# Down projections of both feed-forward parts: three token tiles side by side, slab by slab, where two were

## The chip, the cores and the metric

The program runs on the 8 cores of one Trainium2 chip. Each core takes one of the eight prompts (2048 tokens) and 16 of the 128 sample tokens, and the cores exchange nothing. The metric is the device time in microseconds (us) of the slowest core. Engines are named as the profile names them: PE is TensorE's matmul, PEld its weight load, DVE VectorE, ACT ScalarE, POOL GpSimd, SP SyncE.

## What is computed

Two layers. Each has a mixer (layer 0 a chunked spatial-gating unit, layer 1 gated linear attention), then a SwiGLU feed-forward part, every one with an RMS norm ahead and one behind:

```python
def swiglu(x, w13, w2):
    a, b = jnp.split(x @ w13, 2, axis=-1)
    return (jax.nn.silu(a) * b) @ w2
...
        x = x + rms_norm(m, norm_g[i, 1])
        h = rms_norm(x, norm_g[i, 2])
        x = x + rms_norm(swiglu(h, ffn_w13[i], ffn_w2[i]), norm_g[i, 3])
```

The model width is 1024, the inner width 2816 (22 blocks of 128). The change is in `@ w2`, the down projection, of both layers.

## The kernel before

Each engine has a program of its own, written out by hand in Python (`prog_pe`, `prog_act`, `prog_dve`, `prog_pool`, `prog_sp`), and each executes strictly in that order; they meet in semaphores. `e.wait_ge(...)` ahead of an instruction holds back that instruction and all behind it on its engine.

Tokens are worked on in tiles of 128 (0 to 15) and one tile of samples, `S = 16`. Stages have numbers in the names: 5 is the down projection of layer 0 with the norm after it and the norm ahead of layer 1's mixer; 8 is the down projection of layer 1, after which only the output is stored. The order of tiles on PE is `ROWS = [0, 1, 2, 16] + list(range(3, 16))`.

A down projection's tile is 22 matmuls of 512 columns into one PSUM bank and 22 into the next (`out_tile`, lines 567 and 573; the sample tile is line 561). Its weights `w2` come as six slabs in `slotk` (five of 4 blocks, the last of 2), loaded by POOL's DMA queue late in the feed-forward's inner part, when their places come free. `w2_tile` does one whole tile. `w2_first` (matmuls on line 750) does the first tiles together: for each slab, wait for its landing (`slab`), then that slab's matmuls for each of the tiles.

PSUM banks are handed out by `take`: it waits for the instructions that empty the bank's last contents. They come from rings:

```python
BANKS = {3: [[4, 5], [0, 1], [2, 3]], 5: [[0, 1], [2, 3], [4, 5]], 8: [[4, 5], [0, 1], [2, 3]],
         "f0": [[0, 1], [2, 3], [4, 5], [6, 7]], "f1": [[4, 5], [6, 7], [0, 1], [2, 3]]}
```

The last twelve units of the inner part (`f_unit`, lines 619 and 623) go round the rings f0 and f1, so the tenth, eleventh and twelfth of them use banks 2-3, 4-5 and 6-7 in layer 0, and 6-7, 0-1 and 2-3 in layer 1. A unit's first bank is freed by ACT's silu (line 1161), its second by DVE's product (line 1421).

After a tile of stage 5 is complete on PE, this chain runs: ACT squares and sums it (`sq_out`, line 1068), DVE adds epsilon (1433), POOL takes the power (2078), DVE scales and adds the residual (1421, 1446), ACT sums squares again (`sq_in`, 1082), DVE (1456) and POOL (2078), ACT writes the normed tile into `hb` (`hbc`, line 1089). Then PE transposes `hb` (`norm_t`, line 395, 8 matmuls). For tile 0 the transposes stand by themselves ahead of the sample tile; for later ones `between` puts the transposes of tile t-2 between the halves of tile t (those of tile 1 into tile 3). In stage 8 the chain ends with the residual added (1446), which also frees the tile's banks, and there are no transposes.

Of the kernel before, what the change touches and what calls it, by code (L numbers as in the profile page):

```python
# [24 lines left out]
ROWS = [0, 1, 2, 16] + list(range(3, 16))  # L25
# [101 lines left out]
def build_program():  # L127
# [157 lines left out]
    def ps(b, n=512, np_=128, off=0, p0=0):  # L285
        return psum[p0:p0 + np_, b * 512 + off:b * 512 + off + n]
# [10 lines left out]
    def slotk(i):  # L297
        return slotsk[PLACE[i]]
# [4 lines left out]
    def fcols(t):  # L303

        return slice(t * 128, t * 128 + 128) if t < 8 else slice(HALF + (t - 8) * 128, HALF + (t - 8) * 128 + 128)
# [7 lines left out]
    with contextlib.ExitStack() as es:  # L313
# [38 lines left out]
        def take(e, key, banks, frees):  # L352

            before = []
            for b in banks:
                before += [x for x in held.get(b, ()) if x not in before]
                held[b] = frees
            for s, k in before:
                e.wait_ge(*s.at(k))
            bank[key] = banks[0]  # L360
            return banks[0]

        def nxt(name, groups):
            i = ring.get(name, 0)
            ring[name] = i + 1
            return groups[i % len(groups)]
# [15 lines left out]
        def prog_pe(e):  # L382
            last = {}

            def slab(i):
                if i < 2:
                    e.wait_ge(*landed_quarter[i].at(i))
                e.wait_ge(*landed_slab[PLACE[i]].at(i))
# [9 lines left out]
            def norm_t(s_, t, banks):  # L398
                if t == S:
                    transposes(("n", s_, S), lambda kc: hbS[:, kc * 128:(kc + 1) * 128], 2,  # L400
                               [(a_hb, (s_, S))], [(v_ev, (s_, S))], banks)
                else:
                    h = hb[t % 2]
                    transposes(("n", s_, t), lambda kc: h[:, kc * 128:(kc + 1) * 128], 8,
                               [(a_hb, (s_, t))], [(v_ev, (s_, t))], banks)
# [149 lines left out]
            def out_tile(s_, t, act, wts, nk, banks, mid=None):  # L555

                if t == S:
                    b = take(e, ("m", s_, t), banks[0:1], [(v_x, (s_, t))])
                    for k in range(nk):
                        for j in range(4):  # L560
                            x = e.matmul(ps(b, 256, 32, 0, 32 * j), act(k), wts(k)[:, 256 * j:256 * j + 256],
                                         start=k == 0, stop=k == nk - 1)
                    x.then_inc(*mm.up(("m", s_, t)))
                    return
                b = take(e, ("m", s_, t), banks, [(v_x, (s_, t))])
                for k in range(nk):
                    x = e.matmul(ps(b), act(k), wts(k)[:, 0:512], start=k == 0, stop=k == nk - 1)  # L567
                if (s_, t) == (8, 15):
                    x.then_inc(*mm.up(("m", 8, "first")))
                if mid is not None:  # L570
                    mid()
                for k in range(nk):
                    x = e.matmul(ps(b + 1), act(k), wts(k)[:, 512:1024], start=k == 0, stop=k == nk - 1)  # L573
                x.then_inc(*mm.up(("m", s_, t)))
# [3 lines left out]
            def s_chain(s_, step, banks):  # L578
                if step == 0:

                    bank["ss", s_, "out"] = bank["m", s_, S]
                    e.wait_ge(*a_sq.at((s_, S, "out")))
                    e.matmul(ps(bank["m", s_, S], 1, off=256), Ssel[:, :], st(S, 0), start=True,
                             stop=True).then_inc(*mm.up(("ss", s_, "out")))
                elif step == 1:
                    ssum(s_, "in", 3, 1, banks, a_sq.at((s_, S, "in")))
                else:
                    norm_t(s_, S, banks)
# [106 lines left out]
            def w2_need(li, t):  # L695
                if t == S:
                    e.wait_ge(*p_c.at(("gS2", li)))
                else:
                    e.wait_ge(*v_mul.at(("f", li, NFF - 1, group_of(t))))

            def w2_tile(li, s_, t, mid):
                base = F2 if li == 0 else F4
                w2_need(li, t)
                out_tile(s_, t, lambda k: gS2[:, k, :] if t == S else gh[:, k, fcols(t)],
                         lambda k: slotk(base + k // 4)[:, k % 4, :], NFF,
                         [7] if t == S else nxt(s_, BANKS[s_]), mid)
# [31 lines left out]

            def w2_first(li, s_):
                base = F2 if li == 0 else F4  # L740
                for t in (0, 1):
                    w2_need(li, t)
                    take(e, ("m", s_, t), nxt(s_, BANKS[s_]), [(v_x, (s_, t))])
                for kg in range(6):
                    slab(base + kg)
                    for t in (0, 1):
                        b = bank["m", s_, t]
                        for hf in range(2):
                            for k in range(4 * kg, min(4 * kg + 4, NFF)):
                                x = e.matmul(ps(b + hf), gh[:, k, fcols(t)],  # L750
                                             slotk(base + kg)[:, k % 4, 512 * hf:512 * hf + 512], start=k == 0,
                                             stop=k == NFF - 1)
                        if kg == 5:
                            x.then_inc(*mm.up(("m", s_, t)))

            w2_first(0, 5)
            w2_tile(0, 5, 2, None)
            norm_t(5, 0, [6])
            for t in ROWS[3:-3]:
                w2_tile(0, 5, t, lambda t=t: between(5, t))  # L760
# [285 lines left out]
            for i in range(12, 23):  # L1046
                f_unit(1, *hu[i], nxt("f1", BANKS["f1"]))
                if i == 19:
                    mm.table["pair", 1, 0] = mm.n
            f_inner(1, lambda: f_unit(1, *hu[23], nxt("f1", BANKS["f1"])))  # L1050
            w2_first(1, 8)
            for t in ROWS[2:]:
                w2_tile(1, 8, t, (lambda: s_chain(8, 0, [7])) if t == 4 else None)


# [1474 lines left out]
        for prog in (prog_sp, prog_pool, prog_dve, prog_act, prog_pe):  # L2530
            if prog is prog_dve:
                prog_pe(dry)
                for s in sigs:
                    if s in (mm, tr):
                        s.n = 0
                held.clear()
                ring.clear()
            prog(dry)
# [8 lines left out]
        block.vector(prog_dve)  # L2547
        block.scalar(prog_act)
        block.tensor(prog_pe)
    return nc  # L2550

# [33 lines left out]
```

## Time and profile before

| | |
|---|---|
| median of 3 runs | 1610.32 us (1609.84 to 1610.52) |
| profiled execution | 1610.01 us, span of its slowest core 1608.5 us |
| spans of the 8 cores | 1603.6 to 1608.5 us |
| PE busy | 1565.6 us, 97% of the span |
| DVE, ACT, POOL busy | 886.9, 629.9, 394.1 us |
| granted PE clock, core 0 | 0.994 of full on the mean |

The span is from a core's first to its last instruction; the time has the start and end around it, 1.5 us here. PE's share is what it was occupied; what holds the kernel is read from the waits and from the stretch around a stage.

### The profile page before, as it was taken

To read this page: it belongs to the slowest core of one execution; us is meant where nothing else is said; L and a number is where in the kernel's file an instruction comes from. 1 tells how busy PE (TensorE), PEld (TensorE's weight loads), DVE (VectorE), ACT (ScalarE), POOL (GpSimd) and SP (SyncE) were. 2 spreads that over 40 slices of the span, in tenths; PEclk is the share of its full clock that TensorE was granted. 3 is DMA by queue.
4 is the path that set the end of the run, shared out by engine and by line. 5 is a ranking of instruction groups with operands and counts; after the bars stand their busy time and mean duration, and the time that the engine had idled before them with its cause. 6 is when DMAs were issued, how large, how long until landed. Compare 5 with 4: busy or idle time off the path is not lost.

```text
span 1608.5 us, 32050 instructions; the slowest of 8 cores (1603.6 to 1608.5 us)
## 1 busy us (share of the span) xinstructions
PE 1565.6 (97%) x10247; PEld 918.5 (57%) x10356; DVE 886.9 (55%) x1649; ACT 629.9 (39%) x1242; POOL 394.1 (24%) x441
## 2 busy tenths in 40 slices
PE   7999999999999999999989999998999999999998
PEld 5544665545666666554435666665666666664443
DVE  3787755556866665144424666667667666632232
ACT  4433332444344444133335565655433444420111
POOL 2214200111063550211112222234210645310000
PEclk9999999999999999999999999999999999999999
DMA  8883820334342440974395233338244423266222
GB/s 212 161 126 55 132 67 5 132 140 126 49 54 28 53 53 2 169 162 119 117 170 123 91 106 110 118 115 182 69 96 53 54 37 44 27 110 141 105 107 105
DMA packets 114691, 157.94 MB, mean 98 GB/s; under 512 B 7938, under 2 KB 82980, under 8 KB 114532
## 3 DMA queue, kind: packets, MB, share of 16 engines
q0 software_dynamic: 69536, 55.94, 25.4%
q1 hardware_dynamic: 44848, 99.89, 19.0%
q8 instruction: 92, 1.51, 0.4%
q14 instruction: 67, 0.55, 0.1%
q10 hardware_dynamic: 148, 0.05, 0.0%
HBM read 168.09 MB, written 43.71 MB: 132 GB/s over the span
## 4 chain that ended last, share of the span: by engine, by line
PE 87%; DMA 3%; issue 3%; DVE 3%; ACT 2%; POOL 1%; DVEq 0%; ACTq 0%; POOLq 0%
PE ps L629 26%; PE ps L573 10%; PE ps L567 10%; PE ps L527 7%; PE ps L813 7%; PE ps L433 6%; PE ps L799 4%; PE ps L619 3%; PE ps L623 3%; DMA slotk<-ffn_w 2%; PE ps L395 2%; PE ps L750 2%; PE ps L719 1%; PE ps L533 1%; DVE ps L1421 1%
## 5 line engine op out<-in xcount | busy, mean ns | idle before, releaser
L2078 POOL TENSOR_TENSOR stat<-stat,mhalf 128x1 f32<-128x1 f32 (+1 forms) x170 | 104.4, 620 | 734.3 <-DVE stat L1433 351.0
L629 PE MATMUL ps<-hsum,raw 128*128 128x344 bf16 x1632 | 273.9, 309 | 0.7
L629 PEld LDWEIGHTS ps<-hsum,raw 128*128 128x128 bf16 x1632 | 158.5, 98 | 82.4 <-issue 5.6
L1421 DVE TENSOR_TENSOR gh<-gh,ps 128x344 bf16<-128x344 bf16 x264 | 126.2, 510 | 112.1 <-PE ps L623 54.8
L1433 DVE TENSOR_SCALAR stat<-stat 128x1 f32<-128x1 f32 x63 | 9.6, 152 | 259.8 <-ACT hb L1068 243.4
L629 PE MATMUL ps<-hT,wsum 128*128 128x344 bf16 x816 | 152.2, 309 | 0.2
L1068 ACT ACTIVATE hb<-ps 128x1024 bf16<-128x1024 f32 x60 | 61.2, 1020 | 201.5 <-PE ps L573 162.6
L567 PE MATMUL ps<-slotk,gh 128*128 128x512 bf16 x539 | 121.9, 379 | 0.8 <-issue 0.3
L527 PE MATMUL ps<-hT,slot 128*128 128x512 bf16 (+2 forms) x625 | 120.7, 337 | 1.9 <-DVE vg L1572 1.0
L813 PE MATMUL ps<-slot,hT 128*128 128x512 bf16 x488 | 116.1, 384 | 6.4 <-issue 2.8
L573 PE MATMUL ps<-slotk,gh 128*128 128x512 bf16 x536 | 121.4, 379 | 0.7
L433 PE MATMUL ps<-slotk,hT 128*128 128x512 bf16 x453 | 101.9, 379 | 0.6
L629 PEld LDWEIGHTS ps<-hT,wsum 128*128 128x128 bf16 x816 | 73.8, 97 | 48.1 <-issue 18.3
L1421 DVE TENSOR_TENSOR hT<-ps,vecs 128x1024 bf16<-128x1024 bf16 (+2 forms) x76 | 80.0, 1062 | 36.0 <-PE ps L395 35.9
L2035 POOL DMA_DIRECT2D raw<-ffn_w x44 | 39.4, 899 | 238.4 <-PE ps L629 202.9
L567 PEld LDWEIGHTS ps<-slotk,gh 128*128 128x128 bf16 x550 | 53.6, 98 | 64.9 <-issue 0.4
L573 PEld LDWEIGHTS ps<-slotk,gh 128*128 128x128 bf16 x550 | 53.5, 98 | 62.3
L1421 DVE TENSOR_TENSOR ps<-ps,m5s 128x344 f32<-128x344 f32 x102 | 53.5, 525 | 59.0 <-ACT m5s L1168 58.3
L813 PEld LDWEIGHTS ps<-slot,hT 128*128 128x128 bf16 x512 | 49.3, 99 | 59.1 <-issue 9.8
L527 PEld LDWEIGHTS ps<-hT,slot 128*128 128x128 bf16 x640 | 59.2, 98 | 38.3 <-issue 1.4
L619 PE MATMUL ps<-hT,raw 128*128 128x344 bf16 x480 | 79.8, 309 | 0.4 <-issue 0.3
L623 PE MATMUL ps<-hT,raw 128*128 128x344 bf16 x480 | 79.8, 309 | 0.0
(255 smaller groups left out, 2593.6 us busy)
## 6 DMA issues: line engine op xcount, KB each, us to landing
xb<-xr SPq DMA_DIRECT2D x47, 512.0 KB, 3.4
raw<-ffn_w POOLq DMA_DIRECT2D x44, 512.0 KB, 8.3
xr<-xb SPq DMA_DIRECT2D x42, 512.0 KB, 2.9
slotk<-ffn_w POOLq DMA_DIRECT2D x10, 1024.0 KB, 25.3
Sch<-st_in SPq DMA_DIRECT2D x16, 512.0 KB, 4.3
sts<-Sch SPq DMA_DIRECT2D x16, 512.0 KB, 3.5
xb<-xp SPq DMA_DIRECT2D x15, 512.0 KB, 3.3
yp<-xb SPq DMA_DIRECT2D x15, 512.0 KB, 2.6
```

The source lines that it names most:

```text
L433: x = e.matmul(ps(b), hT[:, kc, tcols(t)], v_w(nb, kc), start=kc == 0, stop=kc == 7)
L527: x = e.matmul(ps(b + 1, n), W[:, kc, (cc % 4) * 128:(cc % 4) * 128 + 128], hT[:, kc, c0:c0 + n], start=kc == 0, stop=kc == 7)
L567: x = e.matmul(ps(b), act(k), wts(k)[:, 0:512], start=k == 0, stop=k == nk - 1)
L573: x = e.matmul(ps(b + 1), act(k), wts(k)[:, 512:1024], start=k == 0, stop=k == nk - 1)
L619: x = e.matmul(ps(b, NG), R[:, kc, fs], hT[:, kc, gcols(g)], start=kc == 0, stop=kc == 7)
L623: x = e.matmul(ps(b, NG), R[:, 8 + kc, fs], hT[:, kc, gcols(g)], start=kc == 0, stop=kc == 7)
L629: x = e.matmul(ps(b, NG), w[:, k0 + kc, fs], moving(kc), start=first and kc == 0, stop=kc == 3, skip_group_check=not first)
L799: x = e.matmul(ps(b, 256, off=i * 256), slot(W)[:, kc, h * 128:h * 128 + 128], hT[:, kc, p * 256:p * 256 + 256], start=kc == 0, stop=kc == 7)
L813: x = e.matmul(ps(b), hT[:, kc, tcols(t)], slot(W)[:, kc, :], start=kc == 0, stop=kc == 7)
L1068: e.activation(out=junkw[:, :] if last else hb[t % 2][:, :], in_=ps(b, 1024), func=AF.Square, scale=1.0 / 32, accum_out=st(t, 0)).then_inc ...
L1421: return e.tensor_tensor(out=out, in0=a, in1=b, op=op)
L2078: e.tensor_tensor(out=st(t, b, n), in0=st(t, a, n), in1=mhalf[:, 0:n], op=ALU.pow).then_inc(*p_pow.up(key))
```

## The change

`w2_first` takes tiles 0, 1 and 2 in place of 0 and 1, in both layers. Tile 2 is no longer done alone behind them, and in layer 0 the transposes of tile 0 now stand directly behind `w2_first`.

```diff
             def w2_first(li, s_):
                 base = F2 if li == 0 else F4
-                for t in (0, 1):
+                for t in (0, 1, 2):
                     w2_need(li, t)
                     take(e, ("m", s_, t), nxt(s_, BANKS[s_]), [(v_x, (s_, t))])
                 for kg in range(6):
                     slab(base + kg)
-                    for t in (0, 1):
+                    for t in (0, 1, 2):
                         b = bank["m", s_, t]
...
             w2_first(0, 5)
-            w2_tile(0, 5, 2, None)
             norm_t(5, 0, [6])
             for t in ROWS[3:-3]:
                 w2_tile(0, 5, t, lambda t=t: between(5, t))
...
             w2_first(1, 8)
-            for t in ROWS[2:]:
+            for t in ROWS[3:]:
                 w2_tile(1, 8, t, (lambda: s_chain(8, 0, [7])) if t == 4 else None)
```

On PE, layer 0, from the last slab of `w2_first` on: before, lines 567 and 573 are tile 2, line 395 is the transposes of tile 0 and line 561 the sample tile (semaphore hb is ACT's, raised when the normed tile is written; slotk_62 and slotk_56 hold the fifth and sixth slab, gh the inner activations).

```order
L750 MATMUL ps<-slotk_56,gh_80 128x512 [waits landed_slab2]
L750 MATMUL ps<-slotk_56,gh_80 128x512 x7
L567 MATMUL ps<-slotk_58,gh_80 128x512 [waits mul,silu]
L567 MATMUL ps<-slotk_58,gh_80 128x512 x3
...
L573 MATMUL ps<-slotk_62,gh_80 128x512 x4
L573 MATMUL ps<-slotk_56,gh_80 128x512 x2
L395 MATMUL ps<-ident_70,hb_66 128x128 [waits silu,hb]
L395 MATMUL ps<-ident_70,hb_66 128x128 x7
L561 MATMUL ps<-slotk_58,gS_86 32x256 [waits const,mul]
```

The same place of the changed kernel:

```order
L750 MATMUL ps<-slotk_62,gh_80 128x512 [waits landed_slab8]
L750 MATMUL ps<-slotk_62,gh_80 128x512 x23
L750 MATMUL ps<-slotk_56,gh_80 128x512 [waits landed_slab2]
L750 MATMUL ps<-slotk_56,gh_80 128x512 x11
L395 MATMUL ps<-ident_70,hb_66 128x128 [waits silu,hb]
L395 MATMUL ps<-ident_70,hb_66 128x128 x7
L561 MATMUL ps<-slotk_58,gS_86 32x256 [waits const,mul]
L561 MATMUL ps<-slotk_58,gS_86 32x256 x15
```

The 44 matmuls of tile 2 stood between the last slab's matmuls and the transposes; now they are in the rows of line 750, and 8 matmuls, those of tiles 1 and 2 on the last slab, stand between tile 0's last matmul and its transposes.

On PE, layer 1, from the last unit of the inner part on (lines 619 and 623; semaphore mul is DVE's, silu ACT's), before:

```order
L619 MATMUL ps<-hT_43,raw_82 128x344 [waits landed_raw1,silu]
L619 MATMUL ps<-hT_43,raw_82 128x344 x7
L623 MATMUL ps<-hT_43,raw_82 128x344 [waits mul]
L623 MATMUL ps<-hT_43,raw_82 128x344 x7
L750 MATMUL ps<-slotk_58,gh_80 128x512 [waits mul,silu,landed_slab4]
L750 MATMUL ps<-slotk_58,gh_80 128x512 x15
...
L750 MATMUL ps<-slotk_56,gh_80 128x512 x7
L567 MATMUL ps<-slotk_58,gh_80 128x512 [waits mul,silu]
```

The same place of the changed kernel:

```order
L623 MATMUL ps<-hT_43,raw_82 128x344 [waits mul]
L623 MATMUL ps<-hT_43,raw_82 128x344 x7
L750 MATMUL ps<-slotk_58,gh_80 128x512 [waits mul,silu,landed_slab4]
L750 MATMUL ps<-slotk_58,gh_80 128x512 x23
...
L750 MATMUL ps<-slotk_56,gh_80 128x512 x11
L561 MATMUL ps<-slotk_58,gS_86 32x256 [waits const,mul]
```

The wait on mul and silu that stood ahead of tile 2 (the first row of line 567) is now part of the wait ahead of the first matmul of line 750: tile 2's banks are 2-3, and they were last used by the unit just before.

## Rows read from the trace of the kernel before

**Rows 1.** The page: busy time of PE, and granted clock in 40 slices.

```profile
PE 1565.6 (97%) x10247; PEld 918.5 (57%) x10356; DVE 886.9 (55%) x1649; ACT 629.9 (39%) x1242; POOL 394.1 (24%) x441
...
PEclk9999999999999999999999999999999999999999
```

**Rows 2.** Cores: span and mean granted clock.

```profile
core 0: 1608.5 us, clock 0.994
...
core 4: 1608.1 us, clock 0.995
```

**Rows 3.** Waits of PE, core 0: us in total, times, longest.

```profile
PE ps L781 <- DVE rT L1773: 4.1, 1, 4.1
...
PE ps L750 <- DMA slotk<-ffn_w: 0.6, 1, 0.6
```

**Rows 4.** Timeline of PE, layer 0: start, us, instruction, idle before.

```profile
668.35 13.76 PE L750 MATMUL ps<-slotk,gh 128*128 128x512 bf16 x62
682.68 5.34 PE L750 MATMUL ps<-slotk,gh 128*128 128x512 bf16 x24 [0.57 <-DMA slotk<-ffn_w]
687.86 4.91 PE L567 MATMUL ps<-slotk,gh 128*128 128x512 bf16 x21
...
697.35 0.61 PE L395 MATMUL ps<-ident,hb 128*128 128x128 bf16 x8
...
705.17 0.61 PE L395 MATMUL ps<-ident,hb 128*128 128x128 bf16 x8
```

**Rows 5.** Timeline of ACT in the same stretch.

```profile
687.36 1.02 ACT L1068 ACTIVATE hb<-ps 128x1024 bf16<-128x1024 f32 x1 [19.68 <-PE ps L750]
...
693.71 1.15 ACT L1089 ACTIVATE hb<-xb,stat 128x1024 bf16<-128x1024 f32 x1 [1.10 <-POOL stat L2078]
...
701.38 1.15 ACT L1089 ACTIVATE hb<-xb,stat 128x1024 bf16<-128x1024 f32 x1 [1.39 <-POOL stat L2078]
```

**Rows 6.** The chain that ended last, near 808 us: start, us, what.

```profile
807.07 1.16 ACT hb L1089
...
808.36 0.61 PE ps L395 x8
```

**Rows 7.** Timeline of PE, layer 1.

```profile
1446.28 1.33 PE L623 MATMUL ps<-hT,raw 128*128 128x344 bf16 x8
1447.66 18.94 PE L750 MATMUL ps<-slotk,gh 128*128 128x512 bf16 x86
...
1476.03 2.59 PE L561 MATMUL ps<-slotk,gS 128*32 128x256 bf16 x88
1478.77 3.40 PE L567 MATMUL ps<-slotk,gh 128*128 128x512 bf16 x15 [0.16 <-issue]
```

**Rows 8.** Timeline of DVE, layer 1.

```profile
1447.78 0.52 DVE L1421 TENSOR_TENSOR gh<-gh,ps 128x344 bf16<-128x344 bf16 x1 [1.82 <-PE ps L623]
...
1468.61 1.28 DVE L1446 SCALAR_TENSOR_TENSOR xb<-ps,stat,xb 128x1024 f32<-128x1024 f32 x1
```

**Rows 9.** Timeline of PE, core 0, after its longest wait in the middle.

```profile
836.79 1.01 PE L781 MATMUL ps<-Wg,rT 128*128 128x512 bf16 x2 [4.08 <-DVE rT L1773]
837.60 9.21 PE L813 MATMUL ps<-slot,hT 128*128 128x512 bf16 x31
846.65 0.39 PE L788 MATMUL ps<-LT,Lb 128*128 128x128 bf16 x4
```

**Rows 10.** Windows: us, busy and instructions by engine, granted clock, DMA.

```profile
838.00:840.00 2.00, 2.00 (x6) 0.76 (x5) 0.55 (x2) 1.91 (x5) 0.00 (x0) 0.50 1.07 292
...
842.00:844.00 2.00, 1.95 (x10) 0.88 (x9) 0.00 (x0) 1.98 (x3) 0.00 (x0) 1.00 1.01 209
```

**Rows 11.** Timeline of PE, core 3, at the place of rows 9.

```profile
836.35 1.01 PE L781 MATMUL ps<-Wg,rT 128*128 128x512 bf16 x2 [4.08 <-DVE rT L1773]
837.15 8.07 PE L813 MATMUL ps<-slot,hT 128*128 128x512 bf16 x32
845.06 0.39 PE L788 MATMUL ps<-LT,Lb 128*128 128x128 bf16 x4
```

## The prediction, made before the changed kernel ran

> **What bounds the kernel now.** I began with the page. PE is occupied for 97% of the span, and its granted clock rounds to 0.9 or more in every slice [rows 1]. With so little idle time, a microsecond that PE loses in the middle is very likely lost at the end, and the most that any edit can win by removing a wait is that wait. The spans of the cores come next: core 0 is slowest with 1608.5 us and core 4 is 0.4 us behind [rows 2], so one core's luck can't carry the result far. Then PE's own waits, to see what slab-by-slab work is there to hide: on a slab (line 750) PE waits once, for 0.6 us in the whole program; its longest wait in the middle is another, 4.1 us at line 781 [rows 3]. So the cover that three tiles give to late slabs has 0.6 us to win. That leaves the question what tile 2's 44 matmuls were covering where they stood. For that I laid the timeline of PE around them [rows 4] beside that of ACT [rows 5]. The reader is to see there that tile 2 lies exactly over the chain that makes `hb` of tile 0.
>
> **Layer 0, the slabs.** PE does one matmul of 512 columns every 0.2157 us: tile 2's 44 take from 687.86 to 697.35 [rows 4]. The slab wait of 0.57 us comes ahead of the fifth slab. With three tiles the fifth slab is asked for at 668.35 + 96 x 0.2157 = 689.1, 6.4 us after it had landed at 682.5. The wait is gone. All 132 matmuls are then issued by 668.35 + 132 x 0.2157 = 696.82, 0.53 us ahead of the 697.35 at which the transposes began before. Tile 2's banks 4-5 are no obstacle here, as the unit that used them last is not the last one of the inner part, and one whole unit lies between.
>
> **Layer 0, the chain behind tile 0.** Before, tile 0's last matmul is the 20th of the 24 behind the slab wait, issued at 682.68 + 19 x 0.2157 = 686.78. ACT began `sq_out` at 687.36, 0.58 us later, and had written `hb` at 693.71 + 1.15 = 694.86, 7.50 us after it began [rows 5]. The transposes were only due at 697.35, so 2.5 us of slack were left and PE saw nothing. After the change tile 0's last matmul is the 124th of 132, issued at 668.35 + 123 x 0.2157 = 694.88, because side by side all three tiles finish on the last slab. The chain has the same instructions in the same order on ACT, DVE and POOL (`hbc` of tile 0 stands ahead of `sq_out` of tile 1 on ACT, and the second sum of tile 0 ahead of tile 1 on DVE), so it keeps its length: `sq_out` at 695.46, `hb` at 702.96. From `hb` to a waiting PE takes 0.13 us: elsewhere `hbc` ends at 808.23 and the transposes that waited start at 808.36 [rows 6]. So the transposes start at 703.09 in place of 697.35: **5.74 us later**, and PE is idle for about 6.2 us. Queued behind them on PE are the sample tile, tile 3 and everything else, none of which needs `hb`; they are held by the engine's order alone.
>
> **What is late next.** The transposes of tile 1 stood 7.82 us behind those of tile 0 (705.17 less 697.35 [rows 4]), and `hb` of tile 1 came 702.53 less 694.86 = 7.67 us behind that of tile 0 [rows 5]. That is 0.15 us in favour of PE; the wait doesn't repeat. From tile 4 on a tile is 44 matmuls and 8 transposes, about 10 us, against the 7.67 us of the chain, so the delay stays as it is. Later stages follow PE; their loads are asked for as early as before or later with PE, and I see none that would take back the 5.7 us.
>
> **Layer 1.** Here tile 2 takes banks 2-3, used by the very last unit. Its product on DVE ends at 1447.78 + 0.52 = 1448.30 [rows 8]; with the 0.13 us the first slab's matmuls start at 1448.43 in place of 1447.66 [rows 7]: **0.77 us later**. There are no transposes here. Tile 3 takes tile 0's banks 4-5. They were free at 1468.61 + 1.28 = 1469.89 [rows 8], 4.33 us after tile 0's last matmul (1447.66 + 83 x 0.2157 = 1465.56). Now that is 1448.43 + 123 x 0.2157 + 4.33 = 1479.29, 1479.42 at PE, and tile 3 is due at 1448.43 + 28.47 + 2.74 (the sample tile, 1478.77 less 1476.03 [rows 7]) = 1479.64. No wait, by 0.2 us. No slab wait is there on this core to be won.
>
> **The clock.** After its 4.08 us wait PE came back at half clock: the granted clock is 0.50 from 838 to 840 and 1.00 from 842 on [rows 10], that is 1.2 and then 2.4 GHz. The 32 matmuls of line 813 took 846.65 less 837.60 = 9.05 us where 32 x 0.2157 is 6.90, and the two of line 781 0.81 in place of 0.43: 2.5 us lost on core 0 [rows 9]. Core 3 lost 7.91 - 6.90 + 0.37 = 1.4 us at the same place [rows 11]. My wait of 6.2 us is longer than either, so I expect the clock to fall there too, and the work behind it (8 transposes, 88 narrow matmuls of the sample tile, tile 3) to start at half speed. No row has a long wait ahead of such narrow work. The bounds are 0 (it doesn't fall) and 5.8 us (the transposes and the sample tile, 3.3 us, all at half speed and without effect on the clock, then 2.5 us more). I take 2.4, near the core 0 row: the slowest of several nearly equal cores sets the time, so the worse of them counts. The Trainium skill, in "TensorE: Matmul & The Clock Gate", What's actually happening, advises that the ramp penalty is under 1% of a typical span and that one should not fit to a particular cold count. By that I would drop the term and end at a sum of 6.5; the rows give a term that is small beside the span but over a quarter of this sum, so I keep it.
>
> **More banks in turn.** The 88 matmuls of line 750 go round four banks slab by slab. Those of layer 1 take from 1447.66 to 1447.66 + 18.94 [rows 7], 0.215 us each, the same as tile 2's with one bank at a time. Six banks I cost at nothing. The Trainium skill, in "TensorE: Matmul & The Clock Gate", "A second HAM failure mode: psum-queue depth-cycling", describes kernels whose cycling through PSUM banks leaves small idle times, so that the clock falls and rises again. By the row nothing is added; by the rule each pass would lose something, and it is the fourth rival below.
>
> **The sum.** 5.74 (layer 0, slab wait already taken off) + 0.77 (layer 1) + 2.4 (clock) = 8.9 us on core 0. Core 4, with no other bottleneck, loses the same within some tenths. The profiled execution took 1610.01 us, 1.5 more than its span, and becomes 1618.9; the median of the runs is 0.3 above it, so 1619.2.
>
> **The rivals.**
> 1. *The clock holds, or costs next to nothing.* For: the idle time may fall so that core 0 loses little. Against: rows 9 to 11 all show a loss after a shorter wait. 5.74 + 0.77 = 6.5, so 1616.8 us. Chance 0.14.
> 2. *The narrow margins break.* Tile 1's transposes have 0.15 us and layer 1's tile 3 0.2 us. If the chain of tile 1 gets 1 to 2 us longer, since tile 0's transposes are evicted by DVE between tile 1's own steps, PE waits again: 1620.2 to 1621.5 us. Against: PE at half clock arrives later there, which widens the first margin. Chance 0.08.
> 3. *No slower at all.* The place is the transposes of tile 0. If `hb` of tile 0 were ready 1.7 us after its last matmul, PE would not wait; only the saved 0.57 us and the added 0.77 us would be left, 1610.5 us. It decides at a chain of 1.7 us against a measured 8.1, and nothing in the profile can shorten that chain. What could cover it is a slab wait in the timed runs that the profiled one did not have, of over 8 us; the runs lie within 0.7 us of each other. Chance 0.03.
> 4. *The side-by-side stretch itself loses clock.* Six banks in turn let the clock fall in each pass and lose the 2.5 us of rows 9 twice: 1624.2 us. Against: four banks show none. Chance 0.03.
>
> **How the numbers follow.** The forecast has a chance of 0.72, and its own range is 1617.7 to 1621 (clock term 1.0 to 4). Rivals 1 and 2 are inside a range of 1616.0 to 1622.2, which takes in most of the upper bound of the clock term and leaves out rivals 3 and 4 and little more. What a measurement of this kernel can just tell from no change is about 0.2%, 3.2 us; the forecast is 0.55%. Slower by more than that: 0.94, from the forecast, rivals 1, 2 and 4, less a little for a mis-sized chain. Within 0.2%: 0.05. Faster: 0.01.
>
> **What the changed profile would show.** The wait of line 750 on a slab is gone. PE has one wait of about 6 us at line 395 on ACT's line 1089 near 703 us; that is the central step, and if it is under 3 us the prediction is wrong. The granted clock is near 0.5 for some microseconds behind it, and the sample tile of layer 0 takes about 5 us in place of 2.6. The line 750 of layer 1 begins 0.8 us behind where the last unit ends, on DVE's line 1421. No second wait at line 395 for tile 1. What would make it wrong: an unforeseen wait of the stages behind that ran out anyway, which would absorb the delay, or a clock that stays low through tile 3.

## The result, and the profile after

The changed kernel takes 1618.25 us, the kernel before 1610.32 us: 7.9 us more. The ratio is 1.0050 with a 95% interval of 1.0034 to 1.0067. In a later pair of runs it was 1618.40 against 1610.02 us, ratio 1.0054 (1.0040 to 1.0067). The forecast was 1619.2 us in a range of 1616.0 to 1622.2. Some executions of every kernel show one or both dies at a clearly lower clock and are left out of all medians and ratios here, and on the chip of the experiments from the sample tile to one tile the second die was a little lower in all of them, so their times are compared only with each other. Where an experiment is said to be so many us over the kernel before, that is worked out from the ratio, which can differ from the difference of the two medians by about 1 us.

The cores of the profiled execution, span and mean granted clock:

```profile
core 0: 1615.2 us, clock 0.993
...
core 4: 1614.1 us, clock 0.995
...
core 7: 1616.6 us, clock 0.993
```

Core 7 is now slowest and was fastest before (1603.6 us), core 0 went from 1608.5 [rows 2] to 1615.2. Which core comes last changes from run to run; all eight went up, by 9.4 us on their mean in this pair of profiles. The rows below are of core 7 where nothing else is said. PE's waits, us in total, times and longest (the wait of 6.1 us is there on all eight cores):

```profile
PE ps L395 <- ACT hb L1088: 6.8, 3, 6.1
...
PE ps L780 <- DVE rT L1772: 4.1, 1, 4.1
...
PE ps L750 <- DVE gh L1420: 0.9, 1, 0.9
```

Against [rows 3] the wait of line 750 on the slab's DMA is gone, one of 6.1 us on ACT's `hb` has become the longest, and line 750 has got one on DVE. (Source lines behind 758 are one less than before: 1088 is 1089 of before, 1420 is 1421.) The timeline of PE around the first shows where, and answers to [rows 4]:

```profile
667.43 28.65 PE L750 MATMUL ps<-slotk,gh 128*128 128x512 bf16 x132
702.20 1.01 PE L395 MATMUL ps<-ident,hb 128*128 128x128 bf16 x8 [6.12 <-ACT hb L1088]
703.14 3.75 PE L561 MATMUL ps<-slotk,gS 128*32 128x256 bf16 x88
706.82 4.92 PE L567 MATMUL ps<-slotk,gh 128*128 128x512 bf16 x22
711.58 0.61 PE L395 MATMUL ps<-ident,hb 128*128 128x128 bf16 x8
```

All 132 matmuls run without a gap. Then PE stands for 6.12 us at the transposes of tile 0. Behind them nothing waits again: the transposes of tile 1 follow the matmuls ahead of them directly. ACT in the same stretch, beside [rows 5]:

```profile
694.57 1.02 ACT L1067 ACTIVATE hb<-ps 128x1024 bf16<-128x1024 f32 x1 [27.58 <-PE ps L750]
...
700.91 1.15 ACT L1088 ACTIVATE hb<-xb,stat 128x1024 bf16<-128x1024 f32 x1 [1.10 <-POOL stat L2077]
...
708.58 1.15 ACT L1088 ACTIVATE hb<-xb,stat 128x1024 bf16<-128x1024 f32 x1 [1.38 <-POOL stat L2077]
```

From the start of `sq_out` to the written `hb` it is 700.91 + 1.15 - 694.57 = 7.49 us, where it was 7.50. The chain did not grow; only PE now arrives ahead of it. The windows of the same core give the clock (us, busy and instructions of PE, PEld, DVE, ACT, POOL, granted clock, DMA share, GB/s):

```profile
698.00:699.00 1.00, 0.00 (x0) 0.00 (x0) 0.51 (x1) 0.34 (x1) 0.00 (x0) 0.87 0.22 36
699.00:700.00 1.00, 0.00 (x0) 0.00 (x0) 0.09 (x1) 0.81 (x2) 0.00 (x0) 0.50 0.65 254
...
704.00:705.00 1.00, 1.00 (x24) 0.76 (x20) 0.90 (x2) 0.00 (x0) 0.01 (x1) 0.50 0.75 303
705.00:706.00 1.00, 1.00 (x36) 0.81 (x28) 1.00 (x2) 0.00 (x0) 0.00 (x0) 0.72 0.06 16
706.00:707.00 1.00, 1.00 (x37) 0.68 (x26) 1.00 (x1) 0.96 (x1) 0.00 (x0) 1.00 0.27 106
```

The clock fell from 2.4 to 1.2 GHz in the wait, stayed there when the transposes started at 702.2, and was back within the sample tile, between 705 and 706. Where the two levels meet differs by core: core 3 is still at half speed up to 706 and at 0.54 over the next two us:

```profile
704.00:706.00 2.00, 2.00 (x48) 1.48 (x40) 1.90 (x3) 0.00 (x0) 0.05 (x1) 0.50 0.47 186
706.00:708.00 2.00, 2.00 (x41) 1.24 (x34) 1.21 (x2) 1.15 (x2) 0.37 (x1) 0.54 0.62 252
```

In layer 1, PE and DVE, beside [rows 7, 8]:

```profile
1453.16 1.33 PE L623 MATMUL ps<-hT,raw 128*128 128x344 bf16 x8
1455.43 28.65 PE L750 MATMUL ps<-slotk,gh 128*128 128x512 bf16 x132 [0.94 <-DVE gh L1420]
1484.01 2.58 PE L561 MATMUL ps<-slotk,gS 128*32 128x256 bf16 x88
1486.65 4.91 PE L567 MATMUL ps<-slotk,gh 128*128 128x512 bf16 x22
```

```profile
1454.67 0.51 DVE L1420 TENSOR_TENSOR gh<-gh,ps 128x344 bf16<-128x344 bf16 x1 [1.82 <-PE ps L623]
...
1485.22 1.28 DVE L1445 SCALAR_TENSOR_TENSOR xb<-ps,stat,xb 128x1024 f32<-128x1024 f32 x1
```

DVE's product ends at 1455.18, and PE starts 0.25 us later. Tile 0's banks are free at 1485.22 + 1.28 = 1486.50 (line 1445), and tile 3 starts at 1486.65 without a wait.

**A measure that leaves the scatter out.** The time is that of the slowest core, and stages far from the change move by up to 2 us from core to core. So the experiments are compared by one stretch as well: from the first matmul of line 750 in layer 0 to the first matmul of line 774, which opens the next stage. On the mean of the eight cores of the profiled execution it is 161.95 us before (668.35 to 830.48 on core 0) and 169.66 us after (667.43 to 836.89 on core 7): 7.7 us more. From the start of layer 1's products (line 629) to its line 750 the mean is 1.1 us more (229.64 and 230.73). These two are 8.8 us. The other 0.6 of the 9.4 us lie outside both stretches, where the change does nothing.

### The profile page after: what moved, and what is told of

It is laid out like the page before. It is cut to its first block, busy times and chain, and to the rows that moved or that the text cites. A ratio compares the mean times of both kernels' runs of the same rounds, so it can differ in the third digit from the quotient of the medians.

```text
span 1616.6 us, 32159 instructions; the slowest of 8 cores (1614.1 to 1616.6 us)
## 1 busy us (share of the span) xinstructions
PE 1575.0 (97%) x10356; PEld 918.1 (57%) x10356; DVE 885.9 (55%) x1649; ACT 629.8 (39%) x1242; POOL 394.3 (24%) x441
## 4 chain that ended last, share of the span: by engine, by line
PE 93%; DMA 2%; issue 2%; DVE 1%; ACT 1%; POOL 0%; DVEq 0%; ACTq 0%; POOLq 0%; SPq 0%
PE ps L629 26%; PE ps L567 12%; PE ps L573 12%; PE ps L527 7%; PE ps L812 7%; PE ps L433 6%; PE ps L619 4%; PE ps L623 4%; PE ps L798 4%; PE ps L750 3%; PE ps L395 2%; DMA slotk<-sg_w_in 1%; PE ps L719 1%; PE ps L533 1%; PE ps L830 1%
## 5 line engine op out<-in xcount | busy, mean ns | idle before, releaser
L812 PE MATMUL ps<-slot,hT 128*128 128x512 bf16 x512 | 120.6, 385 | 4.2 <-issue 1.8
L567 PE MATMUL ps<-slotk,gh 128*128 128x512 bf16 x506 | 113.0, 379 | 0.1
L573 PE MATMUL ps<-slotk,gh 128*128 128x512 bf16 x506 | 113.0, 379 | 0.0
L567 PEld LDWEIGHTS ps<-slotk,gh 128*128 128x128 bf16 x506 | 49.4, 98 | 59.8 <-issue 0.5
L573 PEld LDWEIGHTS ps<-slotk,gh 128*128 128x128 bf16 x506 | 49.2, 98 | 57.1
```

Of the source, the lines that this page charges most:

```text
L812: x = e.matmul(ps(b), hT[:, kc, tcols(t)], slot(W)[:, kc, :], start=kc == 0, stop=kc == 7)
```

## The experiments

Theory: in layer 0 PE waits at tile 0's transposes, since tile 2 had covered the norm chain, and then pays for the half clock; in layer 1 it waits for the last unit's product. The main rival: the third tile costs inside the slab-by-slab loop, alike in both layers. Four kernels ran together with the kernel before at 1610.57 us. The edits are shown against the changed kernel where nothing else is said.

**Layer 0 only.**

```diff
-                for t in (0, 1, 2):
+                for t in range(3 if li == 0 else 2):
...
-            for t in ROWS[3:]:
+            for t in ROWS[2:]:
```

> Three tiles side by side in layer 0 only; layer 1 starts with two as before. Theory (in layer 0 the transposes of tile 0 stand directly behind its last matmuls and wait for the norm chain, then half clock): the whole change cost 7.9 us, of it 0.8 to 0.9 in layer 1, so this takes about 1617.3 us, 7 over the kernel before. Rival (six banks in turn cost in each layer alike): half of 7.9, 1614.3 us.

Measured 1619.14 us, ratio 1.0046 (1.0032 to 1.0060), that is 7.4 us over. The stretch of layer 0 takes 170.0 us on the mean, 8.0 over before, and line 750 of layer 1 has no wait on DVE.

**Layer 1 only.**

```diff
-                for t in (0, 1, 2):
+                for t in range(2 if li == 0 else 3):
...
             w2_first(0, 5)
+            w2_tile(0, 5, 2, None)
```

> Three tiles side by side in layer 1 only. Theory: the one cost is the wait of 0.9 us for the product of the last unit, whose banks tile 2 takes: 1611.1 to 1611.2 us. Rival (six banks in turn cost in each layer alike): 1614.3 us.

Measured 1611.27 us, ratio 1.0008 (0.9998 to 1.0018), 1.3 us over with an interval of -0.3 to 2.9. That excludes the rival's 4 us. The two parts, 7.4 and 1.3 us, make up the whole within their uncertainty. PE's timeline of layer 1, core 6, has the wait of the changed kernel:

```profile
1448.04 12.25 PE L750 MATMUL ps<-slotk,gh 128*128 128x512 bf16 x56 [0.94 <-DVE gh L1421]
```

**Two tiles, transposes early.** The most direct test of the place: an edit of the kernel before, with no third tile.

```diff
             w2_first(0, 5)
-            w2_tile(0, 5, 2, None)
             norm_t(5, 0, [6])
+            w2_tile(0, 5, 2, None)
```

> The kernel before with two tiles side by side, only with the transposes of tile 0 put ahead of tile 2. No third tile and no change in layer 1. Theory (the place of the transposes is what costs): tile 0's last matmul is followed by 4 matmuls in place of 8, so PE waits 0.86 us longer than the 6.1 us measured, about 7.0 us, the slab wait stays, the clock falls; 7 us of wait and 1 to 2.5 us of half clock, 1618.5 to 1620 us. Tile 2 now stands behind the wait, so tile 1's transposes have more cover than before. Rival (the third tile in the slab-by-slab loop costs): nothing, 1610.3 us.

Measured 1620.40 us, ratio 1.0059 (1.0047 to 1.0072), 9.5 us over. PE's timeline, core 0:

```profile
681.96 5.34 PE L750 MATMUL ps<-slotk,gh 128*128 128x512 bf16 x24 [0.25 <-DMA slotk<-ffn_w]
694.29 1.01 PE L395 MATMUL ps<-ident,hb 128*128 128x128 bf16 x8 [6.98 <-ACT hb L1089]
695.09 7.08 PE L567 MATMUL ps<-slotk,gh 128*128 128x512 bf16 x22
702.01 4.91 PE L573 MATMUL ps<-slotk,gh 128*128 128x512 bf16 x22
```

The wait is 6.98 us, 0.86 longer than 6.12, which is the four matmuls fewer (4 x 0.2157). The first half of tile 2 behind it took 6.92 us where it took 4.75 before. The stretch is 171.2 us on the mean, 1.5 more than in the changed kernel. Two lines in another order, with nothing added, cost as much as the whole change or more: the loss of layer 0 is in the order and not in the third tile.

**The wait filled.** 100 matmuls that nothing uses stand in the wait.

```diff
             w2_first(0, 5)
+            take(e, "warm5", [7], [])
+            for k in range(100):
+                e.matmul(ps(7, 128), ident[:, :], ident[:, :], start=k == 0, stop=k == 99)
             norm_t(5, 0, [6])
```

> The changed kernel with 100 matmuls of 128 columns on the identity into PSUM bank 7 ahead of the transposes of tile 0; their result is not used. At the 0.056 us of a 128-column matmul they last 5.6 us of the 6.1 that PE waits. Theory (wait 6.1 us, and then a term of its own for half clock of 1.2 to 2.7 us by core): the wait shrinks to about 0.5 us, the granted clock stays at 1.00, the sample tile takes 2.6 us, and the time falls by the clock term alone, 1.5 to 2.2 us, to 1616.1 to 1616.8 us. Rival (the clock term is not on the path, since the chain of tile 1 is due at the same time anyway): unchanged, 1618.2 us, with a new wait ahead of tile 1's transposes.

Measured 1616.87 us, ratio 1.0038 (1.0025 to 1.0052). PE's timeline and a window, core 4:

```profile
697.16 5.75 PE L759 MATMUL ps<-ident 128*128 128x128 bf16 x100
703.45 0.61 PE L395 MATMUL ps<-ident,hb 128*128 128x128 bf16 x8 [0.54 <-ACT hb L1091]
703.98 2.58 PE L561 MATMUL ps<-slotk,gS 128*32 128x256 bf16 x88
706.73 4.70 PE L567 MATMUL ps<-slotk,gh 128*128 128x512 bf16 x21 [0.16 <-issue]
711.26 0.61 PE L395 MATMUL ps<-ident,hb 128*128 128x128 bf16 x8
```

```profile
704.00:706.00 2.00, 2.00 (x77) 1.96 (x80) 1.49 (x3) 0.30 (x2) 0.55 (x1) 1.00 0.76 258
```

The clock stays at 1.00 and the sample tile takes 2.6 us again. To compare it with the changed kernel on one chip, both ran once more.

> The changed kernel once more, as the measure for its neighbours on this chip. Theory: 7.9 us over the kernel before, with a wait of 6.1 us at the transposes of tile 0 on every core.

> The kernel of filled once more, beside the changed kernel on one chip. By the trace of filled the stretch of layer 0 takes 1.8 us less on the mean of the cores than in the changed kernel. Theory: 1.5 to 2 us faster than changed_2. Rival (no clock term on the path): the same.

Measured 1618.40 us for the changed kernel and 1616.67 us for the filled one, ratios 1.0054 (1.0040 to 1.0067) and 1.0039 (1.0026 to 1.0052): the 1.7 us between them have the expected size, but the two intervals overlap. The stretch is sharper: 169.75 us against 167.84, and 167.84 was also that of the first filled run. So the clock term is 1.9 us on the mean of the cores.

**The sample tile ahead of the transposes.** This and the next three ran together, beside the kernel before at 1614.35 us.

```diff
             w2_first(0, 5)
+            w2_tile(0, 5, S, None)
             norm_t(5, 0, [6])
-            for t in ROWS[3:-3]:
+            for t in ROWS[4:-3]:
```

> The changed kernel with the sample tile of layer 0 put ahead of tile 0's transposes, so that its 2.5 us cover part of the wait. A plain reading of the 6.1 us wait (rival) gives 2.5 us back and perhaps the clock term: 1614 to 1615.7 us. Theory (behind the chain of tile 0 stands that of tile 1, 7.67 us later on ACT): the first wait shrinks to about 3.5 us, but between the transposes of tiles 0 and 1 only 5.2 us of matmuls are left, so a second wait of up to 2.4 us appears ahead of tile 1's transposes; together about 5.9 us, and only part of the clock term can be won, 1616.5 to 1618 us.

Measured 1621.99 us, ratio 1.0049 (1.0032 to 1.0065), which hardly differs from the whole change. Core 0:

```profile
701.52 1.01 PE L395 MATMUL ps<-ident,hb 128*128 128x128 bf16 x8 [3.60 <-ACT hb L1089]
702.76 6.88 PE L567 MATMUL ps<-slotk,gh 128*128 128x512 bf16 x21 [0.22 <-issue]
709.47 0.61 PE L395 MATMUL ps<-ident,hb 128*128 128x128 bf16 x8
```

Core 2, timeline and windows:

```profile
703.31 0.61 PE L395 MATMUL ps<-ident,hb 128*128 128x128 bf16 x8 [3.60 <-ACT hb L1089]
703.75 4.91 PE L567 MATMUL ps<-slotk,gh 128*128 128x512 bf16 x22
710.97 0.61 PE L395 MATMUL ps<-ident,hb 128*128 128x128 bf16 x8 [2.30 <-ACT hb L1089]
711.41 6.60 PE L573 MATMUL ps<-slotk,gh 128*128 128x512 bf16 x22
```

```profile
704.00:706.00 2.00, 2.00 (x11) 0.94 (x10) 1.62 (x3) 0.17 (x2) 0.55 (x1) 1.00 0.77 260
...
712.00:714.00 2.00, 2.00 (x6) 0.76 (x5) 1.90 (x3) 0.00 (x0) 0.55 (x1) 0.50 0.65 246
```

The first wait shrank to 3.60 us on every core as expected, but the stretch only to 168.0 us on the mean, 1.7 less. What came behind it differs by core. On core 2 the clock stayed at 1.00 through the first wait, and the second wait that I had expected came, 2.30 us ahead of tile 1's transposes; the clock fell only behind that. On the other seven cores the clock fell behind the first wait, and what I had not foreseen is what that does to the second: tile 3's first half took longer, 6.7 us on core 0 in place of 4.75. There the second wait was only 0.6 to 0.9 us (cores 4 to 7) or nothing (cores 0, 1 and 3): on core 0 the transposes of tile 1 came 7.95 us behind those of tile 0, just over the 7.67 us at which their `hb` is ready. Half clock stood where the wait would have been.

**All of layer 0's first transposes later.**

```diff
             w2_first(0, 5)
-            norm_t(5, 0, [6])
-            for t in ROWS[3:-3]:
+            w2_tile(0, 5, S, None)
+            w2_tile(0, 5, 3, lambda: norm_t(5, 0, [6]))
+
+            def fourth():
+                norm_t(5, 1, [6])
+                s_chain(5, 0, [7])
+
+            w2_tile(0, 5, 4, fourth)
+            norm_t(5, 2, [6])
+            for t in ROWS[6:-3]:
                 w2_tile(0, 5, t, lambda t=t: between(5, t))
```

> The changed kernel with layer 0's first transposes moved back: the sample tile, then tile 3 with the transposes of tile 0 between its halves, tile 4 with those of tile 1 between its halves, those of tile 2 behind tile 4, and the old order from tile 5 on. Theory (all of the loss of layer 0 is the wait at the transposes and the half clock behind it): no wait on ACT near 700 us, the clock stays at 1.00, at most about 1 us of a new wait at the transposes of tile 3; layer 1's 0.9 us stays. 1610.8 to 1612 us. Rival (six banks in turn, or the later start of tile 0's norm, costs by itself): 1614 us or more.

Measured 1617.90 us, ratio 1.0017 (1.0005 to 1.0029), 2.7 us over where 0.5 to 1.7 had been expected. The time alone doesn't exclude the rival's 3.7 us, but the stretch does: it takes 163.5 us, 6.2 less than in the changed kernel and 1.5 more than before. Core 0:

```profile
698.69 4.69 PE L567 MATMUL ps<-slotk,gh 128*128 128x512 bf16 x21 [0.27 <-issue]
703.22 0.61 PE L395 MATMUL ps<-ident,hb 128*128 128x128 bf16 x8
...
715.37 0.35 PE L583 MATMUL ps<-stat,Ssel 128*128 128x1 f32 x2 [1.60 <-ACT junkq L1069]
```

The wait near 700 us is gone. What was left came at another place than I had expected: not at tile 3's transposes but at the sample tile's small sum, whose square on ACT (714.75 to 715.13) stands behind the chains of tiles 0 and 1 and most of that of tile 2.

**Layer 1's banks as well.** An edit of the kernel just above.

```diff
                 for i, (f, g) in enumerate(tail_units()):
-                    f_unit(li, f, g, nxt(name, BANKS[name]))
+                    bk = nxt(name, BANKS[name])
+                    if li == 1 and i > 8:
+                        bk = [[0, 1], [2, 3], [6, 7]][i - 9]
+                    f_unit(li, f, g, bk)
```

> The kernel of later_transposes, and in layer 1 the last three units of the inner part use banks 0-1, 2-3 and 6-7, so that the very last one has none that tile 2 takes. Theory: line 750 of layer 1 starts behind the last unit without a wait, 0.9 us less than later_transposes: 1609.9 to 1611.1 us, the same as the kernel before within what can be measured; of the change only the removed slab wait, 0.5 us, is left as a gain. Rival (six banks in turn cost by themselves): slower than before by 2 us or more.

Measured 1617.07 us, ratio 1.0019 (1.0002 to 1.0036), which by time is neither to be told from the kernel that it edits nor from the rival's 2 us. The trace settles what became of the wait: no core has it any more, and on core 3 line 623 starts at 1444.98 and the next matmul, of `w2_first`, at 1446.15, 1.17 us later and without a wait, where the same step took 2.27 us with the wait. The rival is settled by the last experiment of this section.

**One tile only.** An edit of the kernel before.

```diff
             def w2_first(li, s_):
-                for t in (0, 1):
+                for t in (0,):
...
             w2_first(0, 5)
+            w2_tile(0, 5, 1, None)
             w2_tile(0, 5, 2, None)
...
             w2_first(1, 8)
-            for t in ROWS[2:]:
+            for t in ROWS[1:]:
```

> The kernel before with only tile 0 done slab by slab; tiles 1 and 2 follow alone, in both layers. It shows what side-by-side tiles cover. The fifth slab landed at 682.5 us; one tile asks for it 32 matmuls, 6.9 us, after the start at 668.35. Theory: a slab wait of about 7 us in layer 0 and 5 to 7 us in layer 1, nothing at the transposes, and possibly half clock behind the wait: 1620 to 1626 us. Rival (slabs land in time whatever is done): 1610.3 us.

Measured 1631.23 us, ratio 1.0106 (1.0088 to 1.0124), 17 us over and more than the 10 to 16 expected. Core 0:

```profile
677.46 3.57 PE L750 MATMUL ps<-slotk,gh 128*128 128x512 bf16 x8 [3.79 <-DMA slotk<-ffn_w]
683.15 4.22 PE L750 MATMUL ps<-slotk,gh 128*128 128x512 bf16 x12 [2.12 <-DMA slotk<-ffn_w]
...
PE ps L750 <- DMA slotk<-ffn_w: 11.8, 4, 3.8
```

Two waits in each layer, 11.8 us in all, which is a little less than the 12 to 14 expected; what I had left too small is the half clock: the eight matmuls between the two waits and the twelve behind the second take 7.8 us in layer 0, where 20 x 0.2157 is 4.3. So the second tile beside the first is worth 17 us, and the third had at most the 0.2 to 1.0 us of slab wait that four of the eight cores still had in layer 0, and 0.2 us on one core in layer 1.

**Everything mended.** An edit of the kernel with layer 1's banks changed.

```diff
-            def fourth():
-                norm_t(5, 1, [6])
-                s_chain(5, 0, [7])
-
-            w2_tile(0, 5, 4, fourth)
+            w2_tile(0, 5, 4, lambda: norm_t(5, 1, [6]))
+            s_chain(5, 0, [7])
             norm_t(5, 2, [6])
```

> The kernel of both_mended with the small sum for the sample tile (a matmul that waited 1.60 us for ACT in later_transposes) put behind tile 4 in place of between its halves, 4.7 us later on PE. Theory: that wait goes and nothing new comes, so the stretch from the first slab's matmuls to the end of layer 0's down projection takes the 161.6 us that cores without a slab wait take before; the time is that of the kernel before, within 1 us (up to 0.5 us faster from the slab wait). Rival (every later step of the stage has its own wait in turn): still 1 to 2 us over it.

Measured 1610.17 us beside 1610.02 us for the kernel before, ratio 1.0000 (0.9991 to 1.0009). With three tiles side by side in both layers and the steps around them moved, the loss is gone as far as the time can show it, which is to 1.4 us; so six banks in turn don't cost the 2 us of the rival above. No gain is left either. The stretch takes 162.6 us, not the 161.6 expected, because one more wait came up, this time at tile 3's transposes (core 0):

```profile
725.18 0.61 PE L395 MATMUL ps<-ident,hb 128*128 128x128 bf16 x8 [0.82 <-ACT hb L1096]
```

It gives back more than the slab wait had won: the stretch is 0.6 us longer on the mean than the 161.95 us of the kernel before. None of the kernels beats the kernel before.

## Why the prediction was right

The direction, the central mechanism and the size of the whole came out, though two terms of the sum were mis-sized. One by one:

- *The chain behind tile 0, 5.74 us.* Right. The wait is 6.12 us (I had 6.2), the chain kept its length at 7.49 us, and with the wait filled, so without the clock term, the stretch is 167.84 - 161.95 = 5.9 us longer on the mean of the cores: about 6.2 for the four without a slab wait to save and about 5.6 for the four with one. The experiment with two tiles shows that the place of the transposes causes it.
- *The clock, 2.4 us.* The mechanism was right and the size a little large: 1.9 us on the mean (169.7 less 167.84). I had taken the worse of two cores at one place. Here the spread is of the same kind: the sample tile took 3.4 us on core 2 and 4.8 us on core 3, where I had expected 5. The term is 0.1% of the span, within the under 1% that the Trainium skill gives for a typical kernel in "TensorE: Matmul & The Clock Gate", What's actually happening; but dropping it for that would have missed 1.9 us of an effect of 7.9.
- *Layer 1, 0.77 us.* The cause was right, the size too small: 1.10 us on core 7 (2.27 us from the start of line 623 to line 750, where it was 1.17). Of the 0.33 us missed, 0.12 are that PE started 0.25 us after DVE's product and not 0.13; that price was of a wait on ACT. The other 0.21 are one matmul: the start of 1447.66 that I took on core 0 is 1.38 us behind line 623, where six of the eight cores have 1.17, and its row [rows 7] has 86 of the 88 matmuls, so it seems to begin with the second.
- *What is late next.* Right in both places: no second wait for tile 1, none for tile 3's banks in layer 1. Half clock widened the first margin, so the changed kernel doesn't test it: on core 7 `hb` of tile 1 is written at 709.73 and its transposes start at 711.58. The filled kernel does: at full clock they stand 7.81 us behind those of tile 0 on core 4, and don't wait. In layer 1 0.15 us were left.
- *More banks in turn, nothing.* Right: `w2_first` of layer 1 runs from 1455.43 to 1484.01, 132 matmuls in 28.58 us or 0.2165 us each, and the granted clock is 1.00 in the windows from 1455 to 1463. Layer 1 alone costs no more than its wait.
- *The sum.* 8.9 predicted; the stretches give 7.7 + 1.1 = 8.8 on the mean of the cores, and the slowest core moved by 8.1 in the profile and 7.9 in the median. That 8.8 comes so near to 8.9 is luck: the clock term was 0.5 us too large and layer 1's 0.3 too small. The difference to 7.9 is which core is last: core 0 of before carried a slab wait and began line 750 of layer 0 up to 2.7 us later than others (668.35, the earliest 665.67), and in the profile after it began first of all, so the core for which the sum was made moved by only 6.7 us.

Of the rivals the first (clock costs nothing, 1616.8) lies 1.5 us below the measured time and the forecast 0.9 us above it, so the time alone hardly decides between them; what excludes it is the granted clock of 0.50 in the windows and the 1.9 us of stretch that the filled kernel gives back. The second to fourth did not happen.

## What to carry to other kernels

Before work is moved, ask what it covers where it stands: tile 2 was the cover of tile 0's norm chain, and its own cost was the same at either place. Side-by-side accumulation makes all its tiles finish together at the end, so the first one's consumers start late; the number of tiles should be the least that hides the transfers, unless those consumers are moved back with it. A wait of some microseconds on TensorE is to be counted with the half clock behind it, on the mean 1.9 us here on top of 6.1.

## What was not expected

- A wait and the half clock can stand in for one another: with the sample tile moved ahead, 2.5 us less of the first wait gave only 1.7 us. On one core a second wait of 2.30 us came; on the others slow matmuls took up most or all of the time in which PE would have waited for the next `hb`.
- The clock fell behind a wait of 3.60 us on seven cores and not on the eighth, and in the kernel with one tile two waits of 3.79 and 2.12 us, with eight matmuls between, had those eight at half speed.
- Each repair uncovered the next consumer with little slack (1.60 us at the sample tile's sum, then 0.82 us at tile 3's transposes), since ACT works through the chains of three tiles one after another, 7.7 us each.
